# Hybrid mixing and PEER kernel: the next tile's mixing and top-k as one chain within a segment

## What was changed

The segment of tile t now makes all of tile t+1, pieces 0 to 49, as one chain, and nothing of tile t+2. The segment of tile 1 no longer touches tile 3, and its tail has other halves. The loop runs over t = 2 to 6 instead of 2 to 5 and two peeled segments. SyncE's loads and stores, the credit of the shared buffer `pre`, and the copy of the next rows on ScalarE move accordingly. The second half of the late projection units' weights is issued on SyncE instead of ScalarE, the order of the units changes, and so does the queue that stores `w_dram`.

```diff
--- before.py
+++ after.py
@@ -80,24 +80,21 @@
 LATE_MIX = phase(list(range(7, 23)) + list(range(31, 37)),
                  [1, 2, 4, 5, 7, 8, 10, 11, 12, 13, 15, 15, 16, 17, 18, 20, 25, 26, 27, 28, 29, 30])
 LATE_MIX_PE = tensor_phase(LATE_MIX, **route_phase(21, 2), n35=31)
-NEXT_MIX = phase(list(range(23)) + list(range(31, 37)),
-                 [31, 33, 34, 35, 36, 37, 38, 39, 40, 41, 43, 44, 45, 46, 47, 48, 49, 51, 51, 53, 55, 56, 57,
-                  61, 61, 63, 63, 63, 63])
-NEXT_MIX_PE = tensor_phase(NEXT_MIX, **route_phase(59, 2))
-FIRST_TAIL = phase(range(37, 50), [33, 34, 38, 40, 42, 44, 46, 48, 50, 52, 54, 60, 61])
-FIRST_TAIL_PE = {48: 60, 49: 62}
+FIRST_TAIL = phase(range(37, 50), [32, 33, 35, 36, 38, 39, 41, 42, 44, 45, 47, 55, 56])
+FIRST_TAIL_PE = {48: 53, 49: 58}
 MIX = phase(list(range(23)) + list(range(31, 37)),
-            [7, 9, 11, 13, 15, 17, 19, 21, 23, 25, 27, 29, 31, 33, 35, 36, 37, 39, 39, 41, 43, 45, 47,
-             53, 55, 57, 59, 61, 63])
-MIX_PE = tensor_phase(MIX, **route_phase(49, 1))
-TAIL = phase(range(37, 50), [1, 3, 10, 14, 18, 20, 22, 26, 28, 30, 32, 50, 52])
-TAIL_PE = {48: 51, 49: 54}
+            [7, 9, 11, 12, 13, 15, 16, 18, 19, 21, 22, 24, 25, 27, 28, 29, 30, 31, 31, 32, 33, 34, 35,
+             39, 40, 41, 42, 43, 44])
+MIX_PE = tensor_phase(MIX, n20=33, n22=36, n23=36, n24=36, n25=37, n26=37, n27=38, n28=39, n29=39, n30=40, n35=45)
+MIX_ACT = {n: half for n, half in MIX.items() if n < 23}
+TAIL = phase(range(37, 50), [45, 46, 47, 48, 49, 50, 51, 52, 53, 54, 55, 58, 59])
+TAIL_PE = {48: 57, 49: 60}
 FOLD_SLOT, FOLDS = 1, 2
 SUM_AT, ROWS_AT = 4, 6
 CONVS = range(6, 18)
 NCHUNK = 22
 PARTS = [(0, 256), (256, 384), (640, 384)]
-LATE = [c for c in range(2, NCHUNK) if c not in CONVS]
+LATE = [18, 19, 20, 21, 2, 3, 4, 5]
 LATER = list(CONVS) + [0, 1] + LATE
 LOADS = list(range(NCHUNK)) + LATER
 UNITS = [(c, c, 0) for c in range(NCHUNK)] + [(NCHUNK + i, c, p) for i, c in enumerate(LATER) for p in (1, 2)
@@ -236,6 +233,7 @@
         p_tap0 = [sem(f"p_tap0{u}") for u in range(2)]
         p_conv = [sem(f"p_conv{u}") for u in range(2)]
         p_stored = [sem(f"p_stored{u}") for u in range(2)]
+        p_late_free = sem("p_late_free")
         s_keys = sem("s_keys")
         s_keys_ps = sem("s_keys_ps")
 
@@ -375,10 +373,10 @@
             dve.sem_inc(p_conv[u], 1)
             dve.sem_inc(p_psfree[u], 1)
 
-        def late_weights(act, i):
+        def late_weights(engine, i):
 
             for at, src in columns_of(LATE[i]):
-                act.dma_start(late_wbuf[:, i % 4, :, at:at + src.shape[2]], src).then_inc(p_w[i % 4], 16)
+                engine.dma_start(late_wbuf[:, i % 4, :, at:at + src.shape[2]], src).then_inc(p_w[i % 4], 16)
 
         def late_pe(pe, i):
 
@@ -401,7 +399,7 @@
             act.wait_ge(p_ps[u], 1)
             act.sem_inc(p_ps[u], -1)
             if i + 4 < len(LATE):
-                late_weights(act, i + 4)
+                act.sem_inc(p_late_free, 1)
             if i >= 2:
                 act.wait_ge(p_stored[u], 16)
                 act.sem_inc(p_stored[u], -16)
@@ -962,9 +960,21 @@
                     sp.wait_ge(b_h1n_free, 1)
                     sp.sem_inc(b_h1n_free, -1)
                     sp.dma_start(h1n[:, :], wo_v[KD - 1]).then_inc(b_wo_last, 16)
+                    if isinstance(t, int) and t == 1:
+                        keep()
+                        for i in range(4, len(LATE)):
+                            sp.wait_ge(p_late_free, 1)
+                            sp.sem_inc(p_late_free, -1)
+                            late_weights(sp, i)
                     sp.wait_ge(b_wo_free0, 1)
                     sp.sem_inc(b_wo_free0, -1)
                     sp.dma_start(wo[0], wo_v[KD - 2]).then_inc(b_wo0, 16)
+
+                def keep():
+
+                    sp.wait_ge(s_folded, 1)
+                    sp.sem_inc(s_folded, -1)
+                    sp.dma_start(w_dram[:, :], wq[:, KD - 1, :]).then_inc(w_stored, 16)
 
                 def store(t):
                     sp.wait_ge(t_out, 1)
@@ -978,13 +988,17 @@
                         sp.wait_ge(b_projected, 1)
                         sp.sem_inc(b_projected, -1)
                     loads(t)
-                    more_loads(t)
+                    if t < 3:
+                        more_loads(t)
                 with sp.Fori(0, T - 4) as t:
-                    loads(t + 4)
                     store(t)
                     sp.sem_inc(b_pr_free, 1)
-                    more_loads(t + 4)
-                for t in range(T - 4, T - 1):
+                    more_loads(t + 3)
+                    loads(t + 4)
+                store(T - 4)
+                sp.sem_inc(b_pr_free, 1)
+                more_loads(T - 1)
+                for t in range(T - 3, T - 1):
                     store(t)
                     sp.sem_inc(t_free, 1)
                 store(T - 1)
@@ -1413,14 +1427,11 @@
                         if s == 4:
                             boundary_rows()
                         for half in (2 * s, 2 * s + 1):
-                            if ahead > 0:
+                            if ahead:
+                                at(MIX_PE, half, t + 1)
                                 at(TAIL_PE, half, t + 1)
-                            if ahead > 1:
-                                at(MIX_PE, half, t + 2)
                         weighted(t - 1, s)
                         if s == 0:
-                            if ahead > 0:
-                                piece(35, t + 1)
                             norm_rows(2, t_ln)
 
                 pe.wait_ge(b_load, 80)
@@ -1460,13 +1471,11 @@
                     for half in (2 * s, 2 * s + 1):
                         at(LATE_MIX_PE, half, 2)
                         at(FIRST_TAIL_PE, half, 2)
-                        at(NEXT_MIX_PE, half, 3)
                     if s % 2:
                         weighted(0, NSTEP // 2 + s // 2)
-                with pe.Fori(0, T - 4) as t:
-                    segment(t + 2, 2)
-                segment(T - 2, 1)
-                segment(T - 1, 0)
+                with pe.Fori(0, T - 3) as t:
+                    segment(t + 2, True)
+                segment(T - 1, False)
                 seed()
                 norm_rows(2, t_ln)
                 for i in range(NSTEP):
@@ -1586,10 +1595,6 @@
                     act.sem_inc(w_x, -1)
                     nc.scalar.copy(turned_query[:, u % 2, :, :], acc_ps[:, 0:512].rearrange("p (k n) -> p k n", n=P)).then_inc(w_xc, 1)
 
-                def keep():
-
-                    act.dma_start(w_dram[:, :], wq[:, KD - 1, :]).then_inc(w_stored, 16)
-
                 def rows_ahead():
                     nc.scalar.copy(hx, h1n[:, :]).then_inc(b_hx, 1)
                     act.wait_ge(b_hx, 1)
@@ -1653,16 +1658,15 @@
                     weights()
                     root()
                     norm()
-                    if ahead > 0:
-                        act.wait_ge(b_hx_free, 1)
-                        act.sem_inc(b_hx_free, -1)
-                        rows_ahead()
                     for s in range(USEG):
                         for half in (2 * s, 2 * s + 1):
-                            if ahead > 0:
+                            if ahead:
+                                at(MIX_ACT, half, t + 1)
+                                if MIX_ACT[22] == half:
+                                    act.wait_ge(b_hx_free, 1)
+                                    act.sem_inc(b_hx_free, -1)
+                                    rows_ahead()
                                 at(TAIL, half, t + 1)
-                            if ahead > 1:
-                                at(MIX_PE, half, t + 2)
                         if 4 <= s <= 24 and s % 4 == 0:
                             fill(1 + s // 4)
 
@@ -1697,9 +1701,6 @@
                                 fold_out(u - 1)
                     elif s == FOLD_SLOT + 4 * PH // FOLDS:
                         fold_out(4 * PH - 1)
-                        act.wait_ge(s_folded, 1)
-                        act.sem_inc(s_folded, -1)
-                        keep()
                     if s - 1 in LATE_SLOTS:
                         late_act(act, LATE_SLOTS.index(s - 1), norm_w)
                 for u in range(2):
@@ -1723,15 +1724,11 @@
                         if LATE_MIX_PE[22] == half:
                             rows_ahead()
                         at(FIRST_TAIL, half, 2)
-                        at(NEXT_MIX_PE, half, 3)
                     if s in (1, 9, 17):
                         fill(5 + s // 8)
-                with act.Fori(0, T - 4) as t:
-                    segment(t + 2, 2)
-                segment(T - 2, 1)
-                act.wait_ge(t_free, 1)
-                act.sem_inc(t_free, -1)
-                segment(T - 1, 0)
+                with act.Fori(0, T - 3) as t:
+                    segment(t + 2, True)
+                segment(T - 1, False)
                 act.wait_ge(t_free, 1)
```

(15 more changed lines are left out.)

## The computation

```python
h = layer_norm(x, ln_in_g, ln_in_b)
# mixing: one projection to 2824 columns; windowed attention with sinks (8 heads) and
# gated delta rule (4 heads, chunks of 64, a state carried from chunk to chunk)
mix = mixing_sublayer(h, w_in, conv_w, a_sinks, b_a_log, b_dt_bias, b_norm_w, w_out)
h = layer_norm(DN_ALPHA * h + mix, ln1_g, ln1_b)

def peer_sublayer(h, w_query, sub_keys, expert_u, expert_v):
    q = (h @ w_query).reshape(B, S, 8, 2, 128)
    scores = jnp.einsum('bshpd,hpnd->bshpn', q, sub_keys)      # 128 keys each
    s_top, i_top = lax.top_k(scores, 16)
    cand = (s_top[..., 0, :, None] + s_top[..., 1, None, :]).reshape(B, S, 8, 256)
    best, ci = lax.top_k(cand, 16)
    expert = i1 * 128 + i2                                     # from i_top and ci
    gates = softmax(best)
    u = expert_u[expert]                                       # 128 rows of 4 KB per token
    act = gelu(u . h) * gates
    return sum(act * expert_v[expert])                         # 128 rows more per token
h = layer_norm(DN_ALPHA * h + peer_sublayer(...), ln2_g, ln2_b)
```

## Baseline

| | |
|---|---|
| median of 3 runs | 3500.58 us (3499.96 to 3502.67) |
| the profiled execution's own time | 3502.81 us |
| span of the profile | 3501.0 us |
| busy: TensorE, VectorE, GpSimd, ScalarE | 2111.0, 2147.8, 2092.5, 384.1 us |
| DMA | 1195.92 MB, mean 342 GB/s |
| granted TensorE clock, mean | 0.76 |

### Profiler output for the unedited kernel

How to read it: one execution, slowest core, us unless ns; L and a number is a source line. 1 busy time by engine, 2 the same in 40 slices (tenths; PEclk the granted TensorE clock), 3 DMA queues, 4 the chain that set the end, 5 groups by cost and what they waited for, 6 DMA issues and landing times. The chain is left out here.

```text
span 3501.0 us, 34501 instructions
## 1 busy us (share of the span) xinstructions
PE 2111.0 (60%) x9905; PEld 1056.1 (30%) x9905; DVE 2147.8 (61%) x6670; ACT 384.1 (11%) x701; POOL 2092.5 (60%) x2079
## 2 busy tenths in 40 slices
PE   6899968867656757565756465647564333433455
PEld 4665746424324324222422141214221000100111
DVE  4343567675676788578856885688567655545400
ACT  2232133111010010002000110011001000000000
POOL 0000045575743667677767776777677777777675
PEclk9999979887776867776877687868785566555677
DMA  8514267997976989999999999999999999999998
GB/s 277 167 45 130 59 234 276 324 368 281 399 260 211 358 332 409 404 408 392 402 405 405 387 402 406 402 385 395 410 409 391 404 401 410 398 409 409 368 405 331
DMA packets 412550, 1195.92 MB, mean 342 GB/s; under 512 B 58993, under 2 KB 135106, under 8 KB 410434
## 3 DMA queue, kind: packets, MB, share of 16 engines
q0 software_dynamic: 294912, 1073.87, 78.9%
q1 hardware_dynamic: 39970, 75.66, 5.9%
q10 hardware_dynamic: 77472, 44.08, 4.5%
HBM read 1172.46 MB, written 21.00 MB: 341 GB/s over the span
## 5 line engine op out<-in xcount | busy, mean ns | idle before, releaser
L998 POOL DMA_INDIRECT U<-in_expert_u,eidx x1024 | 1059.3, 1034 | 508.4 <-issue 287.5
L1380 PE MATMUL bank<-V,ZH 128*32 128x512 f32 x3712 | 711.9, 907 | 984.5 <-DMA V<-in_expert_v,eidxT 962.4
L2159 DVE CUSTOM_DVE_ANT_0 U<-U,h1c 128x512 f32<-128x512 f32 x1368 | 875.1, 690 | 546.3 <-DMA U<-in_expert_u,eidx 515.7
L1006 POOL DMA_INDIRECT V<-in_expert_v,eidxT x832 | 835.2, 1004 | 331.4 <-issue 231.6
L1380 PEld LDWEIGHTS bank<-V,ZH 128*32 128x32 f32 x3712 | 142.3, 144 | 1452.2 <-issue 1451.2
L2148 DVE CUSTOM_DVE_ANT_0 U<-U,h1c 128x1024 f32<-128x1024 f32 x256 | 303.6, 1225 | 60.1 <-DMA U<-in_expert_u,eidx 44.1
L310 PE MATMUL bank<-V,U 128*128 128x387 f32 (+2 forms) x928 | 277.0, 458 | 12.4 <-PEq L308 12.3
L1028 POOL COPY eidx<-eidx_n 128x128 uint32<-128x128 uint32 x8 | 2.9, 361 | 413.9 <-POOLq L1027 413.9
L310 PEld LDWEIGHTS bank<-V,U 128*128 128x128 f32 x928 | 178.1, 195 | 101.5 <-issue 22.6
L1185 PE MATMUL bank<-wq,arena 128*128 128x512 f32 x400 | 187.2, 616 | 8.9 <-PEq L1308 8.9
L372 DVE SCALAR_TENSOR_TENSOR U<-bank,U 128x384 f32<-128x384 f32 (+3 forms) x108 | 61.8, 573 | 127.2 <-DVEq L367 116.6
(11 more groups left out here) (308 smaller groups left out, 2736.7 us busy)
## 6 DMA issues: line engine op xcount, KB each, us to landing
arena<-in_w_out SPq DMA_DIRECT2D x56, 512.0 KB, 7.7
U<-in_w_in ACTq DMA_DIRECT2D x36, 512.0 KB, 4.0
U<-in_expert_u,eidx POOLq DMA_INDIRECT x1024, 10.7
V<-in_expert_v,eidxT POOLq DMA_INDIRECT x928
raw<-proj_dram SPq DMA_DIRECT2D x8, 1344.0 KB, 32.8
wq<-in_w_query SPq DMA_DIRECT2D x4, 2048.0 KB, 15.9
proj_dram<-U ACTq DMA_DIRECT2D x35, 192.0 KB, 1.9
arena<-w_dram SPq DMA_DIRECT2D x6, 1024.0 KB, 8.5
```

The lines of the kernel that those rows point to most:

```text
L998: pool.indirect_dma_start(U[:, c % NU, :], None, expert_u[0], rows(ap=eidx[:, e, c:c + 1], axis=0)).then_inc(g_u[c % NU], 16)
L1006: pool.indirect_dma_start(V[:, c % NV, :], None, expert_v[0], rows(ap=eidxT[:, e, token:token + 1], axis=0)).then_inc(g_v[c % NV // 2], 16)
L1380: last = nc.tensor.matmul(acc_ps[NSTEP * j:NSTEP * j + NSTEP, 512 * n:512 * n + 512], Zb[:, at - i:at - i + NSTEP], buf[j][:, 512 * n:512 ...
L2159: ins = nc.vector.tensor_tensor_reduce(out=U[:, c % NU, lo:lo + D // 2], in0=U[:, c % NU, lo:lo + D // 2], in1=rows[:, lo:lo + D // 2], sc ...
```

## Expected

The prediction took the kernel as bound by its gathers from 1300 us on. Its sum was 3500.6 - 45 (starvation recovered) + 12 (compressed chain) = 3468 us, with 3437 to 3503 us to hold it 8 times in 10.

## Measured

Run time stayed within half a per cent, up by 0.22%.

The changed kernel took 3509.85 us in the median (36 runs), the kernel before 3501.5 us in the runs beside them (37 runs). The ratio is 1.0022, with a 95% interval of 1.0015 to 1.0029. The profiled execution has a span of 3511.0 us against 3501.0 us.

The account below looks back on a forecast made before the run.

Parts of the forecast that it names:

- gathering bounds the loop: From 1300 us on, DMA share stays 1.02 to 1.03 near 400 GB/s; time comes only from stretches where DMA engines starve.
- 45 us recovered by taking tile 3's mixing out of the segment of tile 1: Slices between 1050 and 1250 us miss 55 us of gathering; the change was given 45 of them.
- the earlier index list: Tile 2's tail moves earlier, so the index GpSimd wants at the end of tile 1's segment comes sooner; no separate size.
- The 65.3 us of waits: In tile 1's segment, GpSimd waits 65.3 us in 15 waits for buffers VectorE and TensorE have not released.
- 12 us for the compressed chain: Later tiles' mixing in about 38 half-steps instead of 56 starves gathering 2 to 3 us in each of five segments.
- The way to the other side: VectorE and TensorE fall behind the eight-row rings, some 12 us in each of five segments: 3516 us; slower 0.12.
- Its sign: Before 1050 us, tile 2's dense mixing already makes VectorE and TensorE fall behind by more than the rings hold.
- The late weights on SyncE are worth nothing: Issuing the late weights on SyncE was taken to bring no change in time.
- the moved 7 MB: Tile 3's loads move from a stretch with idle DMA to a full one; already counted in the sum as idle time recovered.

## Afterwards

### Why the prediction was wrong

The forecast was 3468 us, in a range of 3437 to 3503 us; the kernel took 3509.85 us, 1.0022 times the kernel before. The main cause is that one tile's mixing, top-k and tail now stand so close in each segment of the loop that the in-order streams of TensorE and VectorE release the gather's buffers late. With the compressed mixing table alone put into the kernel before, the time rose from 3502.67 to 3565.63 us, with 16 to 18 us more of lost gathering in each of the four segments that carry it. "Lost" means here the length of a stretch times (1 - rate/409), as 409 GB/s is what full stretches move.

- **That gathering bounds the loop, so that only starved stretches can be won or lost, was right.** Gathering time lost accounts for the whole difference of the two traces (+10 us of 3501): 69 us were won, 74 lost in the loop, 6 lost before it, and 1 won at the end.
- **45 us recovered by taking tile 3's mixing out of the segment of tile 1 was the right mechanism, and too small.** The segment shrank from 381.3 to 310.6 us; 19 us of that is 8 MB of loads that moved to a later segment, 52 us is starvation that ended. Another 17 us ended in the first 50 us of the next segment, where leftover work had stood (rate 241 GB/s before, 381 after). That makes 69 us. About 13 of them lie ahead of 1050 us, a stretch from which the prediction expected nothing. With tile 2's tail put back at its old place the segment still took 312.8 us, so it was tile 3's mixing that had starved it. Part of the prediction's reason was the earlier index list, and that did not matter. The 65.3 us of waits that it ascribed to VectorE and TensorE are all waits for the expert_u ring, which VectorE frees, and 46.3 of them lie inside that segment.
- **12 us for the compressed chain, 2 to 3 us in each of five segments, was the step that failed.** The compressed chain cost 18, 13, 12, 13 and 18 us of gathering in the five segments, 74 us in all. The figure had been argued from VectorE's busy share, 295 us of 400. That share is a mean, and the loss arises in places. In the changed kernel's segment of tile 4 VectorE is still busy only 70%, but two levels of the triangular inverse in one step keep TensorE from the sums of expert_v for 20 us, and GpSimd, which issues both gathers in one queue, stops: 6 us lost. Another 5 us are lost beside the output projection and the router, where TensorE is busy 77%, and 7 us beside the tail, where VectorE is busy 87%. With the first eleven pieces at their old pitch the rate at the first place was 408 GB/s in place of 323, and 14 us were lost in 47 us of the squeezed tail instead, with VectorE busy 85%. With the lookup of expert numbers left out, which takes 17 us of VectorE's work out of each loop segment, four of the five segments became only 0 to 4 us shorter, and one 8 us.
- **The way to the other side was named, and its total came close partly by luck.** As a rival the prediction gave 12 us in each of five segments and a time of 3516 us. It kept the gain of 45 us, which was 69, and its cost of 60 us was 74, so two errors of the same kind cancel. Its sign was the dense mixing of tile 2 in the segment of tile 1, which lost 55 us before 1050 us; the sum took the smaller figure without a row for it.
- **"The late weights on SyncE are worth nothing" was wrong as well, by some 6 to 8 us.** They delay the last slice of the output projection's weights in the same queue from 645 to 669 us, and TensorE waits 26 us for it instead of 4. Tile 0's segment took 361.1 to 364.1 us in three profiles with those weights on ScalarE and 367.6 to 374.7 us in four with them on SyncE. The order of the units and the queue of one store changed with them and were not run apart.
- **That the moved 7 MB cost nothing beyond the idle time recovered was right.** Tile 6's segment grew by 35 us, 17 of bytes and 18 of starvation.

### What to carry to other kernels

When a saturated gather runs beside a chain of small handovers, an engine's mean busy share does not say what the chain costs. Look at it place by place: the longest stretch in which an engine releases no buffer, against what the rings hold, and the stretches in which its share is near full. Size a denser schedule by a place of the same trace that is already that dense. Moving work out of a starved stretch pays only if it does not have to be squeezed into every repetition of a loop: one stretch gave back 69 us, and five segments paid 74. And a load that waits for a late buffer should not stand in a queue ahead of one that is wanted soon.

### What the hardware showed that was not expected

- In the changed kernel's segment of tile 4 a wait of 5.33 us on GpSimd came with a mean rate of 323 GB/s over 30 us (a loss of 6 us), while the 14.4 us wait that ended at 2098 us cost less: from 2086 to 2110 us the mean was 364 GB/s, a loss of 3 us. Some 1.9 MB of the next tile's inputs and of weights, issued by SyncE from 2076 us on, were there to be moved meanwhile, which is the likely reason. The length of a wait does not say what it costs.
- Full stretches of gathered 4 KB rows hold 409 GB/s in this program on one core. The Trainium skill, in "DMA: Bandwidth & Descriptors", section "Where 436 GB/s comes from", puts the ceiling of the ports at 435 GB/s, and the 409 lie below it. The same section gives about 358 GB/s as a core's limit at the HBM and says that this limit binds for HBM to SBUF; this trace shows more, and the measurement decides.
- TensorE's granted clock in the changed kernel's loop segments was 0.69 to 0.72, before it was 0.73 to 0.77 in the like segments of tiles 3 to 5. In the stretch without sums from 1969.2 to 1992.5 us it was 0.57, and a group of the inverse's matmuls took 0.63 us there that takes 0.39 us one level later, where the clock was 1.00. TensorE had been idle for up to 2.7 us at each handover before. How much of the 12 to 18 us a segment the clock adds was not separated.
